# Continuing a weight stream through the mixers of a second block, on one core of a Trainium2 chip

**Profiler page.** One profiled execution on the slowest core, in us unless ns is written; L12 is line 12 of the kernel. 1 busy time (PEld: TensorE's weight loads), 2 busy tenths in 40 slices (PEclk: granted clock), 3 DMA queues, 4 the chain that ended last, 5 costly groups with the idle time before them and its releaser, 6 DMA issues. The chain is left out here.

```text
span 3697.3 us, 43039 instructions
## 1 busy us (share of the span) xinstructions
PE 3379.6 (91%) x15928; PEld 2697.2 (73%) x15928; DVE 1783.6 (48%) x2033; ACT 1113.1 (30%) x2118; POOL 1157.5 (31%) x1369
## 2 busy tenths in 40 slices
PE   6999989999999998888768899979898799999997
PEld 5667868888888885567556678867766588888886
DVE  4555223413132446828443766658232654543546
ACT  3333123111111234511222454545333411111113
POOL 3222323222222340024123245537513332222223
PEclk9999999999999999989979999989999899999998
DMA  3000111111111111021011001113221111111112
GB/s 89 26 24 26 40 29 46 46 48 49 49 49 48 49 49 26 0 45 38 21 36 45 21 27 32 29 55 100 84 26 55 37 54 49 46 52 49 49 49 77
DMA packets 363347, 163.52 MB, mean 44 GB/s; under 512 B 78128, under 2 KB 360240, under 8 KB 363184
## 3 DMA queue, kind: packets, MB, share of 16 engines
q1 hardware_dynamic: 356080, 161.28, 15.5%
q10 hardware_dynamic: 7104, 0.03, 0.1%
HBM read 157.07 MB, written 4.19 MB: 44 GB/s over the span
## 5 line engine op out<-in xcount | busy, mean ns | idle before, releaser
L239 POOL TENSOR_TENSOR ff_lo<-ff_raw,ff_hi 128x256 fp32r<-128x256 f32 x312 | 265.5, 853 | 622.2 <-ACT ff_hi L218 622.2
L331 POOL TENSOR_TENSOR cf_lo<-cf_raw,cf_hi 128x256 fp32r<-128x256 f32 x280 | 220.0, 796 | 524.0 <-ACT cf_hi L325 523.6
L218 ACT ACTIVATE ff_hi<-ff_raw 128x256 fp32r<-128x256 f32 x312 | 129.9, 417 | 648.3 <-PE psum_all L263 642.5
L347 PE MATMUL psum_all<-h_hi,cf_hi 128*128 128x512 f32 x704 | 278.5, 396 | 13.7 <-POOL cf_lo L331 8.0
L347 PE MATMUL psum_all<-h_lo,cf_hi 128*128 128x512 f32 x704 | 277.4, 394 | 0.0
L347 PE MATMUL psum_all<-h_hi,cf_lo 128*128 128x512 f32 x704 | 277.1, 394 | 0.0
L263 PE MATMUL psum_all<-ff_in_hi,ff_hi 128*128 128x512 f32 x608 | 237.5, 391 | 0.0
L263 PE MATMUL psum_all<-ff_in_lo,ff_hi 128*128 128x512 f32 x608 | 236.5, 389 | 0.0
L263 PE MATMUL psum_all<-ff_in_hi,ff_lo 128*128 128x512 f32 x608 | 236.5, 389 | 0.0
L325 ACT ACTIVATE cf_hi<-cf_raw 128x256 fp32r<-128x256 f32 x280 | 110.8, 414 | 400.3 <-PE psum_all L347 395.1
L263 PE MATMUL psum_all<-h_hi,dr_hi 128*128 128x512 f32 x448 | 185.4, 414 | 19.6 <-POOL dr_lo L239 11.9
(11 more groups left out here) (466 smaller groups left out, 8305.1 us busy)
## 6 DMA issues: line engine op xcount, KB each, us to landing
cf_raw<-ffn_w_up_dram SPq DMA_DIRECT2D x88, 256.0 KB, 2.8
ff_raw<-w_up_dram SPq DMA_DIRECT2D x64, 256.0 KB, 2.7
ff_raw<-w_down_dram SPq DMA_DIRECT2D x64, 256.0 KB, 2.7
dr_raw<-w_in_dram SPq DMA_DIRECT2D x56, 256.0 KB, 2.8
cf_raw<-ffn_w_down_dram SPq DMA_DIRECT2D x48, 256.0 KB, 2.7
mp_raw<-w_in_dram SPq DMA_DIRECT2D x36, 256.0 KB, 2.9
wh_raw<-w_in_dram SPq DMA_DIRECT2D x32, 256.0 KB, 2.8
ca_raw<-ca_wo_dram SPq DMA_DIRECT2D x32, 256.0 KB, 2.7
```

What stands on the lines that cost most here:

```text
L218: self.nc.scalar.activation(self.hi[slot][:, :], self.raw[raw][:, at:at + 2 * P], ACT.Copy) \
L239: self.nc.gpsimd.tensor_tensor(self.lo[slot][:, :], self.raw[raw][:, at:at + 2 * P], self.hi[slot][:, :].bitcast(F32), ALU.subtract).then_ ...
L331: self.nc.gpsimd.tensor_tensor(self.lo[slot][:, :], self.raw[piece % self.RAWS][:, at], self.hi[slot][:, :].bitcast(F32), ALU.subtract).th ...
L347: last = self.nc.tensor.matmul(out[:, at:at + step], wt[slot][:, w], x[:, x_at], start=(k == 0 and m == 0), stop=(k == self.kts[t] - 1 and ...
```

**Starting point.**

- time, median of 3 executions: 3697.27 us (3697.21 to 3701.7)
- the profiled execution's own time: 3699.07 us
- its span: 3697.3 us
- TensorE busy: 3379.6 us, 91% of the span
- VectorE, ScalarE, GpSimd busy: 1783.6, 1113.1, 1157.5 us
- granted clock of TensorE, mean of the span: 0.96

**Computes.**

```
h = rmsnorm(x, norm_g)
z = h @ w_in                                   # 1024 x 3072: 24 tiles of 128 columns
qa, ka, va, glu_a, glu_b, pool_in, sgu_u, sgu_v, gates = split(z)      # 8 x 256, and 4 x 256 gates
y_a = neighborhood_attention(qa, ka, va, rpb)  # 16 rows of 64 tokens, 8 heads
y_b = silu(layernorm(conv31(glu_a * sigmoid(glu_b)) + dw_b)) @ conv_pw # depthwise, 31 taps
y_c = (window_mean(pool_in) - pool_in) @ pool_w * pool_scale           # windows 2, 4, 8, 16
y_d = gelu(u) * (ws @ layernorm(gelu(v)) + bs)                         # within chunks of 128 tokens
x = x + (concat(y_a, y_b, y_c, y_d) * silu(gates)) @ w_out
x = rmsnorm(x, final_g)
```

**Change tried.** All 24 tiles of block two's `w_in` now run in block one's `ff` phase, as a continuation of its weight stream (class `Mixers`, given to `linears` as `then`). The order is a0 b0 a1 b1, v, pool, u, sg gate, attention's gate, q, pool gate, k, conv gate, [two pointwise tiles], v of attention: tiles 0 to 23. Between the tiles stand the layer norms' sums and variances, the transposes and token products of the spatial gating, the pooling's product and the pointwise product. Phases `prep`, `mp`, `ln`, `po`, `sg`, `pw` are gone. Attention comes last, and its result is multiplied with its gate while it is taken from PSUM. Its scratch moves from `mix` to the region of the former input. The taps are loaded at the end of phase `dr`. ScalarE instead of VectorE copies the transposed v and ws and scales the pooling's product.

```diff
@@ linears(core, name, stages, sb=None, then=None) @@
+        if then:
+            then.follow(stream, stages[-1], prod, taken, fed, got[own_sems:])
...
+            if then:
+                then.split_hi(act, 0)
             middle(*before)
+            if then:
+                then.scalar(act)
@@ diff_and_retention, sync, at its end @@
+            with nc.allow_non_contiguous_dma("taps, a channel a partition"):
+                for dst, src in later:
+                    sp.dma_start(dst, src).then_inc(later_loaded, 16)
+            sp.wait_ge(later_loaded, 16 * len(later))
@@ first_block @@
-            + ffn + [Stage(a["w_in_2"][0], 6, scale_to(core, z), normed, fed=True, opening=fold, finish=norm_x, unroll=True)], sb)
+            + ffn, sb, Mixers(core, a, c_in, g, z, mix2, normed))
@@ neighbourhood_attention, end of a pass @@
-                    own.mark(nc.vector.tensor_copy(
-                        mix[rows, ds(i * T, T)].rearrange("p (r n) -> p r n", n=COLS_W),
+                    gate = mix[rows, ds(i * T, T)].rearrange("p (r n) -> p r n", n=COLS_W)
+                    own.mark(nc.vector.tensor_tensor(
+                        gate, core.ps[rows, 4 * BANK:8 * BANK].rearrange("p (r n) -> p r n", n=P)[
+                            :, :, (g % 2) * 64:(g % 2) * 64 + 64], gate, ALU.mult))
@@ Mixers, new: what TensorE does @@
+        for t in range(len(MIX_TILES)):
+            if t == PW_AT:
+                for m in range(2):
+                    self.pw.product(pe, core.bank(4 + 2 * m, T), self.cv, m, m, src_ready=self.cv_made if m == 0 else None)
+            product(t)
+            if t == 0:
+                self.fold.pe_stat(pe)
+            elif t == 2:
+                turn_ws()
+            elif t == 6:
+                pe.wait_ge(self.ws_ready, 1)
+                pe.wait_ge(self.shaped, SHAPED["v", 1])
+                total(self.v, 4).then_inc(self.summed, 1)
+            elif t == 7:
+                variance(0)
+            elif t == 9:
+                turn_v()
+            elif t == 10:
+                mix_tokens()
+            elif t == 14:
+                mix_pool()
+            elif t == 17:
+                pe.wait_ge(self.conv_done, 1)
+                pe.wait_ge(self.pool_ready, 2)
+                total(self.acc, 4).then_inc(self.summed, 1)
+            elif t == 18:
+                variance(1)
@@ Mixers, new: what ScalarE does @@
+        for t in range(1, len(MIX_TILES)):
+            if t == PW_AT:
+                for m in range(2):
+                    self.pw.split_hi(act, m, m)
+            self.split_hi(act, t)
+            if t == 1:
+                self.fold.act_rstd(act)
+            shape(t - 1)
+            if t == 4:
...
+            elif t == 7:
+                square(0)
+            elif t == 8:
+                inverse_root(0)
+            elif t == 9:
+                bend(0)
+            elif t == 10:
...
+            elif t == 15:
...
+            elif t == 18:
+                square(1)
+            elif t == 19:
+                inverse_root(1)
+            elif t == 20:
+                bend(1)
@@ Mixers, new: what VectorE does (conv(n): n steps; the first 7 and last 7 have one tap, 24 have two) @@
+        evict(0)
+        between(range(0, 4))
+        evict(1)
+        between(range(4, KT))
+        gate_input(0)
+        evict(2)
+        conv(5)
+        evict(3)
+        conv(2)
+        gate_input(1)
+        conv(1)
+        evict(4)
+        conv(3)
+        evict(5)
+        conv(3)
+        evict(6)
+        centre(0)
+        conv(2)
+        evict(7)
+        dve.wait_ge(self.bias_loaded, 80)
+        pool_start(0)
+        pool_level(0, 0)
+        scale(0)
+        evict(8)
+        pool_level(0, 1)
+        conv(2)
+        evict(9)
+        conv(4)
+        evict(10)
+        conv(2)
+        add_tokens()
+        evict(11)
+        gate("sg_gate", self.u[0], 0)
+        conv(2)
+        gate("sg_gate", self.u[1], 1)
+        evict(12)
+        pool_start(1)
+        pool_level(1, 0)
+        pool_level(1, 1)
+        evict(13)
+        pool_level(1, 2)
+        pool_level(1, 3)
+        evict(14)
+        conv(3)
+        evict(15)
+        conv(4)
+        evict(16)
+        conv(5)
+        dve.sem_inc(self.conv_done, 1)
+        evict(17)
+        dve.wait_ge(self.pool_ready, 2)
+        gate("pool_gate", self.pool[0], 0)
+        centre(1)
+        gate("pool_gate", self.pool[1], 1)
+        evict(18)
+        scale(1)
+        evict(19)
...
+        evict(20)
+        evict(21)
...
+        evict(22)
+        evict(23)
@@ Mixers, new: what SyncE does beside the tiles @@
+        sp.dma_start(self.inv[:, :], self.c_in["inv_count"]).then_inc(self.bias_loaded, 16)
...
+            if t == PW_AT:
+                for m in range(2):
+                    self.pw.load(sp, m, m, plain_views(a["conv_pw_2"][0], 2, m * P))
+                sp.wait_ge(self.pw.split_done, self.late.before + self.pw.SLOTS)
```

More of the change, by code:

```diff
@@ L776, in loop, with linears @@
                     body(i, s)
-def linears(core, name, stages, sb=None):
+def linears(core, name, stages, sb=None, then=None):
     nc = core.nc
@@ L788, in linears @@
         sems += tuple(f"{signal}{n}" for signal in Operand.SIGNALS)
-    with core.phase(name, *sems) as (block, *got):
+    own_sems = len(sems)
+    with core.phase(name, *sems, *(then.SIGNALS if then else ())) as (block, *got):
         stream.signals(got[:6])
@@ L809, in _ @@
                 st.loop(pool, lambda i, s: st.wt.split_lo(pool, i * 2 + s, s))
+            if then:
+                then.gpsimd(pool)
         @block.tensor
@@ L837, in _ @@
                 st.loop(pe, lambda i, s: body(st, i, s))
+            if then:
+                then.tensor(pe)
         @block.scalar
@@ L889, in _ @@
                 st.loop(dve, lambda i, s: body(st, i, s), st.unroll)
+            if then:
+                then.vector(dve)
 def linear(core, name, w, tiles, take, pair=None, operand=None, **more):
@@ L1658, in prepare_mixers @@
-def prepare_mixers(core, a, c_in, pad, taps, inv):
-    nc = core.nc
-    wide = T + 2 * PADC
-    with core.phase("prep", "loaded") as (block, loaded):
-        @block.sync
-        def _(sp):
-            sp.dma_start(inv[:, :], c_in["inv_count"]).then_inc(loaded, 16)
-            with nc.allow_non_contiguous_dma("taps, a channel a partition"):
-                for k in range(2):
-                    sp.dma_start(taps[:, k * CONV:(k + 1) * CONV],
-                                 a["conv_dw_w_2"][0][:, k * P:(k + 1) * P].rearrange("j p -> p j")).then_inc(loaded, 16)
-            sp.wait_ge(loaded, 48)
-        @block.vector
-        def _(dve):
-            for k in range(2):
-                nc.vector.memset(pad[:, k * wide:k * wide + PADC], 0.0)
-                nc.vector.memset(pad[:, (k + 1) * wide - PADC:(k + 1) * wide], 0.0)
@@ L1892, in second_block, with mix_pool @@
-def second_block(core, a, c_in, g, z, h):
+                        at = (4 + 2 * k) * BANK + n * P
+                        last = nc.tensor.matmul(core.ps[64 * hh:64 * hh + 64, at:at + P],
+                                                self.v_tok[:, k * T + n * P + 64 * hh:k * T + n * P + 64 * hh + 64],
+                                                self.wsT[:, (2 * k + hh) * P:(2 * k + hh + 1) * P], start=True, stop=True)
+                last.then_inc(self.sg_mixed, 1)
+        def mix_pool():
+            pe.wait_ge(self.pool_w_loaded, 64)
+            pe.wait_ge(self.pool_done, 2)
+            pe.wait_ge(self.sg_added, 2)
+            for k in range(2):
+                for c in range(0, T, BANK):
+                    last = nc.tensor.matmul(core.bank(4 + 2 * k, BANK, c), self.pool_w[:, k * P:(k + 1) * P],
+                                            self.pool[k][:, c:c + BANK], start=True, stop=True)
+                last.then_inc(self.pool_mixed, 1)
```

520 lines of the change are left out of this document (265 added, 255 removed).

**Forecast.** TensorE bounds the kernel where the weight stream flows, latencies elsewhere. Stream end 1635.1 + attention 168.3 - 1.4 + 1.0 = 1803.0 for what ended at 1893.99: 91.0 less, 3606 us, range 3600 to 3626.

**Effect.** New time over old: 0.974, so faster.

| | before | after |
|---|---|---|
| median of the runs beside each other | 3699.48 us (4 runs, 3697.21 to 3703.23) | 3603.97 us (4 runs, 3602.72 to 3605.62) |
| profiled execution: own time, span | 3699.07, 3697.3 us | 3602.72, 3600.9 us |
| granted clock, mean of the span | 0.96 | 0.97 |

The ratio is 0.974, with a 95% interval of 0.9728 to 0.9752: 95.5 us less by the medians, 96.4 by the spans. The prediction was 91.0 less: 3606, in a range of 3600 to 3626.

What follows compares the result with a forecast made beforehand.

Steps and rivals of the forecast that it cites:

- The stream: Block two's tiles in `ff`: 18 more at 10.88, 195.8 us, plus 29.6 of inserted work; predicted +225.4.
- the inserted work: TensorE between the stream's tiles: sums 14.3, pooling 3.6, transposes 2.6, token products 3.7, pointwise 5.4; 29.6 us, all on the path.
- The upper price of the pooling's product: Pooling's product in the stream: 6.71 us as in its own phase instead of 3.6, +3.1.
- the mixers' own work: Rival for the stream's pace: mixers, not weights' place, slow matmuls; 0.32 us a tile, 7.7 in all, 3614; 7 in 100.
- the rest of `mp`'s loss: Phase `mp` before: of 23.2 us lost over 18 tiles, 5.8 by the pace, the rest by waits.
- The chain of `mp`: Rival in the stream: VectorE's tile outgrows TensorE's, delaying ScalarE's splits; about 17 us, 3623; 13 in 100.
- my check tile by tile: VectorE, ScalarE and SyncE queues in the stream: nothing makes TensorE wait; ScalarE tightest, about 2.5 us left.
- Table loads: About eight in the stream at 1.28 us, hidden in ScalarE's slack; rival that they reach TensorE: 10.3 us, 3616; 5 in 100.
- Attention: Attention after the stream: 168.3 us, less 1.4 for the dropped scaling, plus 1.0 for clearing; predicted -0.4.
- The clearing of semaphores: Moves from ahead of `sg` to ahead of attention: +1.0 us.
- The scaling that left: Attention's start: no scaling of x follows the last eviction any more, 1.4 us less.
- The taps' loads: Issued behind `dr`'s last weights, 45 us ahead of the next phase's first load: covered; without that, 6.9 us.

Runs made afterwards that it cites:

- Experiment 3: Kernel after the change, with each of the four inserted sums over channels computed twice on TensorE: 3617.04 us, ratio 0.9776.
- Experiments 1 and 2: 1: kernel after, `ff` weights moved up by 416 bytes, 3635.47 us; 2: kernel before, `mp` weights first in the arena, 3696.61 us against 3700.28.
- 12: Kernel after, only the raw weight buffers moved up by 64 bytes, split parts on a multiple of 512: 3605.94 us, ratio 0.9745.
- experiment 4: Kernel after, the convolution's taps bunched beside tiles from 4 on, so VectorE's tile gets longer than TensorE's: 3613.01 us, ratio 0.9765.

**Why the prediction was right.**

**The stream.** +224.6 us, said +225.4. The step from one tile to the next was 10.88, so 195.8 for 18 of them, and 28.8 for the inserted work where I had 29.6. Most of the 0.8 is the sums, at 3.43 and not 3.57 (4 x 0.14 = 0.6). The upper price of the pooling's product did not come about: with the clock up it took 3.6. Experiment 3 shows that these terms belong in the sum in full.

**The pace.** I had read from the two paces, 10.88 and 11.20, that the weights' place makes the difference, and gave the other reading, the mixers' own work, 7 in 100. Experiments 1 and 2 show the place from both sides, and 12, with the trace of the first, shows that it is the place of the stationary operand. One reading of the prediction was too simple: it put the rest of `mp`'s loss, 17.4 us, down to waits. By the earlier trace rows TensorE was without a matmul for 219.00 - 208.65 = 10.35 us of that stage; a granted clock of 0.97 over 219.0 us is, by my estimate (0.03 x 219.0), some 6.6 more. With its weights at `mp`'s offset the stream's 24 tiles would take 7.7 us more by the count (7.44 in the first experiment's profile), and since the feed-forward layer uses the same buffers, its tiles too: 96 in all at 0.32 are 31 us, 31.5 were measured, a third of the gain.

**No wait came back.** TensorE waits for nothing in the stream, and its clock stayed at 1.00. The chain of `mp`, first among the rivals, stayed away: where the taps stand, VectorE's lateness never went beyond tenths. (At the opening it was larger, as said above, with 1.2 us to spare for tile 2's product; my check tile by tile began at tile 4.) Its taps had a median of 1.29 us where the earlier trace rows has 1.63, so that the six behind one eviction took 8.0 to 8.4 and not the 8.8 of my count:
```profile
L1889 DVE SCALAR_TENSOR_TENSOR mix<-mx_padded,g_conv_taps,mix x60: 1271/1285/1833, 1382.8 to 1553.6; 128x1024 f32<-128x1024 f32 x60
```
My chain itself was partly wrong (experiment 4): lateness reaches TensorE first by the inserted work that waits for ScalarE's results. Its price of 17 us was not reached by that edit.

**Table loads.** I counted about eight in the stream; there are ten, since logarithm and exponential each load a table (L1815, L1816). None reaches TensorE.
The Trainium skill (ScalarE: Activation LUTs, Table sets: the hidden batching unit) would have these batched by set. By its rule each switch costs, and it does cost ScalarE 1.28 us; in this kernel 27 more of them cost the time nothing that can be measured.

**Attention.** -1.8, said -0.4. The clearing of semaphores did move there: 1.58 us lie between the last eviction's end, 1636.21, and the first load, where before the load came 0.38 us behind the scaling of x: +1.2 for the +1.0 said. The scaling that left gave its 1.4. The further -1.6 are three small things: the bias loads left 2.45 and not 2.95 us behind the first load, TensorE started on them 0.45 sooner, and the rest of the phase was 0.6 shorter, with a mean clock of 0.92 for 0.90. Those I had not foreseen, and no run here isolates them. They may be nothing but variation: in the ten variants that have attention's code as in the kernel after, the stretch took 166.31 to 168.52 us, and the 167.9 of my sum lies among them. The gate in the last copy was free: four took 4.97, the plain copies 4.98.

**Taps and later phases.** The taps' loads stood 45 us ahead of the next phase, as said, and cost nothing that shows: `ff`'s first load came at 547.94 and not 545.55, but the stretch's start at 1341.48 is 0.7 late, and among the variants, alike up to there, it lay between 1339.63 and 1342.64. That all later phases would only be shifted was said of the change; the -4.0 there is mostly cross attention's clock (-4.9), which varies in one and the same code. That it fell in the profile before and held in the one after may be chance, but isn't shown to be: it fell in both profiles of the kernel before, and in 5 of the 12 of the kernel after and its variants. Taken off the profiles' 96.4 it leaves 92.4, 1.4 from the sum of 91.0. How much of it lies in the medians can't be told from profiles, since only one run of each kernel has one.

**What to carry to other kernels.**

Before two phases are merged, compare their pace per tile where neither waits, and find out why it differs: here a third of the gain hung on where in the partition the weights lay. Work put between the tiles of a stream that TensorE bounds costs its full duration, and the rest is a schedule: for each queue, count the time from a tile's end until it is free for the work that the next tile needs. Check also who waits for the inserted work's own inputs, as that is what gives way first.

**What the hardware showed beside this.**

- TensorE's loads of stationary operands (128 x 128 of float32r, 512 bytes a partition) from places 32, 64, 128 or 416 bytes past a multiple of 512 slow the matmuls of a product from 10.88/48 = 0.227 to 11.20/48 = 0.233 us, at a granted clock of 1.00. Places at 0 and 256 do not. With 31 us of 3604 it is the largest single effect that an edit had here.
- In the fourth experiment the granted clock was 0.50 from 1466 to 1468 us, right behind a wait of 1.95 us in a stream with a mean of 0.99, and 1.00 again from 1470 on; it cost 1.7 us.
- After one and the same wait of 1.91 us the granted clock fell in 7 of 14 profiles and held in 7. Between the profiles of before and after this stretch differs by 4.9 us; the four runs of one kernel lie 2.9 (after) and 6.0 us (before) apart.
- ScalarE did 81 table loads in 296 us in place of 10 with 2.8 us more for the stream.
